# Output gate of an mLSTM layer computed between the steps of its prompt recurrence

## The diff under test

The two gate blocks leave the projection. A new class computes them inside the recurrence, in 4 blocks of 256 columns, 9 tiles each, 36 tiles in all; a tile is cut into 2 runs of 12 products. Four runs come before the first chunk, and the other 68 are spread over the 32 head pairs. The sigmoid is made as 0.5 tanh(z/2) + 0.5. The activations stay in memory through the recurrence. The gate's weights lie where x was, so that x is loaded again at the end of the recurrence, and w_out waits for each tile of it. The scores have one buffer instead of two, since the gate needs two banks of PSUM. The loops over chunks are unrolled on all engines. A chunk's result is stored at the second head pair of the next chunk.

```diff
+class OutGate:
+    W = CB // 2
+    BLOCKS = A_H * A_V // W
+    PARTS = 2
+    HALF = KC // PARTS
+    TILES = BLOCKS * NT
+    RUNS = TILES * PARTS
+    BANKS = 2
+    SLOTS = 3
+    EARLY = 4
...
+    def load(self, sp, p):
+        b, part = divmod(p, self.PARTS)
+        if p:
+            sp.wait_ge(self.split_done, p)
+        else:
+            sp.wait_ge(*self.x_read)
+        sp.dma_start(self.raw, self.wv[:, part * self.HALF:(part + 1) * self.HALF, b * self.W:(b + 1) * self.W]).then_inc(self.loaded, 16)
+
+    def split(self, pool, p):
+        b, part = divmod(p, self.PARTS)
+        ks = slice(part * self.HALF, (part + 1) * self.HALF)
+        if b >= 2 and part == 0:
+            pool.wait_ge(self.psum_ready, (b - 1) * NT)
+        pool.wait_ge(self.loaded, 16 * (p + 1))
+        round_high(pool, self.g, self.wh[b % 2][:, ks], self.raw).then_inc(self.high_sem, 1)
+        pool.wait_ge(self.high_sem, p + 1)
+        pool.tensor_tensor(self.wl[b % 2][:, ks], self.raw, f32(self.wh[b % 2][:, ks]), ALU.subtract).then_inc(self.split_done, 1)
...
+    def products(self, pe, r):
+
+        u, part = divmod(r, self.PARTS)
+        b, tile = divmod(u, NT)
+        if part == 0 and u >= self.BANKS:
+            pe.wait_ge(self.psum_used, u - self.BANKS + 1)
+        if tile == 0:
+            pe.wait_ge(self.split_done, self.PARTS * b + part + 1)
+        xs = slice(tile * P, (tile + 1) * P)
+        for k in range(part * self.HALF, (part + 1) * self.HALF):
+            pe.matmul(self.to(u), self.xth[:, k, xs], self.wh[b % 2][:, k], start=(k == 0), stop=False)
+            pe.matmul(self.to(u), self.xth[:, k, xs], self.wl[b % 2][:, k], start=False, stop=False)
+            ins = pe.matmul(self.to(u), self.xtl[:, k, xs], self.wh[b % 2][:, k], start=False, stop=(k == KC - 1))
+        if part == self.PARTS - 1:
+            ins.then_inc(self.psum_ready, 1)
+
+    def store(self, act, u):
+
+        k = u % self.SLOTS
+        act.wait_ge(self.psum_ready, u + 1)
+        if u >= self.SLOTS:
+            act.wait_ge(self.stored[k], u // self.SLOTS * 16)
+        act.activation(self.stage[:, k, :], self.to(u), ACT.Tanh, scale=0.5).then_inc(self.psum_used, 1)
+        act.wait_ge(self.psum_used, u + 1)
+        act.activation(self.stage[:, k, :], self.stage[:, k, :], ACT.Identity, scale=0.5, bias=self.half[:, :]).then_inc(self.halved, 1)
+        act.wait_ge(self.halved, u + 1)
+        act.dma_start(self.target(u // NT, u % NT, self.W), self.stage[:, k, :]).then_inc(self.stored[k], 16)
...
-        psc, pn = [s.ps(f'scores{n}', [P, 2, CB]) for n in range(2)], s.ps('num_p', [P, 2, CB])
+        psc, pn = s.ps('scores', [P, 2, CB]), s.ps('num_p', [P, 2, CB])
...
-        def chunks(engine, body, chain=None):
-            run(engine, N_C // SLOTS, lambda i: [body(SLOTS * i + slot, slot) for slot in range(SLOTS)], chain, peel_last=True, per=SLOTS * LINKS)
+        def chunks(body):
+            for i in range(N_C):
+                body(i, i % SLOTS)
+
+        def runs_by(unit):
+
+            return AHEAD + (gate.RUNS - AHEAD) * unit // UNITS
...
+                wait(sp, gate.psum_ready, gate.TILES)
+                for t in range(NT):
+                    sp.dma_start(g.x[:, t, :], g.x_tile(t)).then_inc(g.x_loaded[t], 16)
                 wait(sp, final_s, 16 * (A_PAIRS + 1))
...
-                    if j >= 2 or not below(i, 1):
-                        pe.wait_ge(st_done, u - 1)
+                    if j or not below(i, 1):
+                        pe.wait_ge(st_done, u)
...
                 def chunk(i, slot):
                     for j in range(A_PAIRS):
+                        first, *others = range(runs_by(unit(i, j)), runs_by(unit(i, j) + 1))
+                        gate.products(pe, first)
                         if j and exists(i + 1):
                             turn(i + 1, 1 - slot, j - 1)
                         ni, nslot, nj = ahead(i, slot, j, 1)
                         if exists(ni):
                             scores(ni, nslot, nj)
+                        for r in others:
+                            gate.products(pe, r)
                         numerator(i, slot, j)
+                for r in range(AHEAD):
+                    gate.products(pe, r)
...
-                        if j == A_PAIRS - 1 and exists(i - 1):
+                        for n in range(runs_by(u) // gate.PARTS, runs_by(u + 1) // gate.PARTS):
+                            gate.store(act, n)
+                        if j == 1 and exists(i - 1):
                             store(i - 1)
...
-                              [(0, 4, "store", lambda b, t: qkvo[t, :, b * CB:(b + 1) * CB]),
-                               (A_O0, 2, "sigmoid", lambda b, t: qkvo[t, :, A_O0 + b * CB:A_O0 + (b + 1) * CB])],
...
+                                  [(0, 4, "store", lambda b, t: qkvo[t, :, b * CB:(b + 1) * CB])],
...
```

More of the change, by code:

```diff
@@ L3 @@
 from contextlib import ExitStack, contextmanager
+from itertools import accumulate
 fp32 = mybir.dt.float32
@@ L484, with __init__ @@
 class FirstMemory:
[L487 to L491, removed]
+    def __init__(self, s, xth, xtl, low, gate_w):
+        self.xth, self.xtl = xth, xtl
+        ends = list(accumulate((0, 2 * D, D, Linear.BANKS * CB, KC * 2 * A_H)))
+        self.raw_b, self.gain, self.wide, gate_raw = (low[:, a:b] for a, b in zip(ends, ends[1:]))
+        self.gate_raw, self.gate_w = gate_raw.rearrange("p (k n) -> p k n", k=KC), gate_w
+        self.raw_a = s.sb("raw_a", [P, 2 * D])
         pairs = [[s.sb(f"w{i}{part}", [P, KC * CB], fp32r) for part in "hl"] for i in range(2)]
         self.w = [(h[:, :], l[:, :]) for h, l in pairs]
-        self.wide, self.gain = s.sb("wide", [P, Linear.BANKS * CB]), s.sb("gain", [P, D])
         self.bank = [s.ps(f"bank{i}", [P, CB]) for i in range(8)]
@@ L503, in __init__ @@
     def __init__(self, nc, g, s, mem, tag, w, segments, gates=None, own=None, made=None, then=None,
-                 raw_free=(), w_free=((), ()), banks_free=(), stage_free=(), guest=None):
-        self.stage_free, self.guest = stage_free, guest
+                 raw_free=(), w_free=((), ()), banks_free=(), stage_free=(), guest=None, late=None, x_again=False):
+        self.stage_free, self.guest, self.late, self.x_again = stage_free, guest, late, x_again
         self.g, self.mem, self.segments, self.gates, self.own, self.made, self.then = g, mem, segments, gates, own, made, then
@@ L581, in sp @@
                     self.guest.sp_in(sp)
+        if self.late:
+            self.late.early_sp(sp)
         if self.guest:
@@ L614, in pool @@
                     self.own.scale_gates(pool, t)
+        if self.late:
+            self.late.early_pool(pool)
     def pe(self, pe):
@@ L731, in dve @@
                     dve.wait_ge(self.psum_ready, u + 1)
+                    if self.x_again and b == 0:
+                        dve.wait_ge(self.g.x_loaded[t], 32)
                     xs = self.g.x[:, t, bl * CB:(bl + 1) * CB]
@@ L753, in dve, with __init__, place, to @@
             self.guest.dve(dve)
+class OutGate:
[8 more added lines that the diff above has]
+    EARLY = 4
+    def __init__(self, g, s, xth, xtl, w, target, x_read):
+        self.g, self.xth, self.xtl, self.target, self.x_read = g, xth, xtl, target, x_read
+        self.wv = w.rearrange("(k p) n -> p k n", p=P)
+        x, n = g.x[:, :, :].rearrange("p t d -> p (t d)"), KC * self.W
+        self.wh, self.wl = g.gate_high, g.gate_low
+        self.raw = x[:, 4 * n:4 * n + self.HALF * self.W].rearrange("p (k n) -> p k n", k=self.HALF)
+        names = ("loaded", "high", "split", "psum_ready", "psum_used", "halved")
+        self.loaded, self.high_sem, self.split_done, self.psum_ready, self.psum_used, self.halved = (s.sem(f"og_{n}") for n in names)
+        self.stored = [s.sem(f"og_stored{i}") for i in range(self.SLOTS)]
+    def place(self, s, banks):
+        self.bank = banks
+        self.stage = s.sb("og_stage", [P, self.SLOTS, self.W])
+        self.half = s.sb("og_half", [P, 1])
+    def to(self, u):
+        return self.bank[u % self.BANKS][:, 0:self.W]
+    def load(self, sp, p):
[14 more added lines that the diff above has]
+        pool.tensor_tensor(self.wl[b % 2][:, ks], self.raw, f32(self.wh[b % 2][:, ks]), ALU.subtract).then_inc(self.split_done, 1)
+    def early_sp(self, sp):
+        for p in range(self.EARLY + 1):
+            self.load(sp, p)
+    def early_pool(self, pool):
+        for p in range(self.EARLY):
+            self.split(pool, p)
+    def products(self, pe, r):
[22 more added lines that the diff above has]
+        act.dma_start(self.target(u // NT, u % NT, self.W), self.stage[:, k, :]).then_inc(self.stored[k], 16)
+    def all_stored(self, act):
+        for k in range(self.SLOTS):
+            act.wait_ge(self.stored[k], self.TILES // self.SLOTS * 16)
@@ L1189, in pe, with mlstm_prompt @@
             pe.matmul(self.p_s, self.chunks[:, :], self.g_head[:, :], start=True, stop=True).then_inc(self.turned, 1)
```

(78 more changed lines are left out.)

## The program it belongs to

```python
def mlstm_mixer(xn, w_in, b_i, b_f, g_head, w_out, c0, n0, m0):
    q, k, v, o, ig, fg = jnp.split(xn @ w_in, [...], axis=-1)
    ...
    (c, n, m), h = lax.scan(mlstm_chunk, (c0, n0, m0), (qc, kc, vc, li, lf))
    ...
    h = h * lax.rsqrt(jnp.mean(h * h, axis=-1, keepdims=True) + EPS)
    h = h.reshape(bsz, t, A_V_WIDTH) * g_head
    h = h * jax.nn.sigmoid(o)
    return h @ w_out, c, n, m

def mlstm_chunk(carry, blk):
    c, n, m = carry
    q, k, v, li, lf = blk
    ...
    s = jnp.einsum('bhtd,bhsd->bhts', q, k) * jnp.exp(dmat - m_t[..., None])
    num = g[..., None] * jnp.einsum('bhvd,bhtd->bhtv', c, q) + jnp.einsum('bhts,bhsv->bhtv', s, v)
    den = g * jnp.einsum('bhd,bhtd->bht', n, q) + jnp.sum(s, axis=-1)
    h = num / jnp.maximum(jnp.abs(den), jnp.exp(-m_t))[..., None]
    c_new = g_c * c + jnp.einsum('bhsv,bhsd->bhvd', ws[..., None] * v, k)
    ...
```

## The kernel as it stood

| | us |
|---|---|
| median of 3 runs | 3442.1 |
| lowest, highest | 3431.62, 3444.08 |
| the profiled execution | 3435.71, span 3434.2 |

### Its profile

How to read it: one execution, slowest core, us unless ns; L and a number is a source line. 1 busy time by engine, 2 the same in 40 slices (tenths; PEclk the granted TensorE clock), 3 DMA queues, 4 the chain that set the end, 5 groups by cost and what they waited for, 6 DMA issues and landing times. The chain is left out here.

```text
span 3434.2 us, 43265 instructions
## 1 busy us (share of the span) xinstructions
PE 3187.3 (93%) x17202; PEld 2740.8 (80%) x17202; DVE 1215.8 (35%) x1952; ACT 596.7 (17%) x1204; POOL 1200.0 (35%) x683
## 2 busy tenths in 40 slices
PE   7999775999999999989999869997699999999999
PEld 6788554799999999967788746665489999999998
DVE  3110456633232323346144065533343233222323
ACT  3111221210000000021121134443212000000000
POOL 4330234432333332324244046661242333343330
PEclk9999668999999999999999969999899999999999
DMA  4321535211111111112222133317531111111111
GB/s 136 106 78 55 153 94 159 80 37 38 38 60 46 39 37 37 43 39 89 74 94 86 50 102 89 92 38 281 198 129 37 37 37 37 46 52 49 37 37 55
DMA packets 186788, 259.18 MB, mean 75 GB/s; under 512 B 34292, under 2 KB 124248, under 8 KB 186664
## 3 DMA queue, kind: packets, MB, share of 16 engines
q1 hardware_dynamic: 154648, 190.60, 18.2%
q10 hardware_dynamic: 30096, 61.62, 5.0%
q0 software_dynamic: 1920, 5.24, 0.4%
HBM read 198.95 MB, written 50.48 MB: 73 GB/s over the span
## 5 line engine op out<-in xcount | busy, mean ns | idle before, releaser
L858 PE MATMUL A_bank<-A_xth,A_w 128*128 128x384 f32 x1056 | 353.0, 334 | 0.0
L858 PE MATMUL B_bank<-B_xth,B_w 128*128 128x384 f32 x1056 | 353.0, 334 | 0.0
L860 PE MATMUL B_bank<-B_xtl,B_w 128*128 128x384 f32 x1056 | 352.9, 334 | 0.0
L860 PE MATMUL A_bank<-A_xtl,A_w 128*128 128x384 f32 x1056 | 352.9, 334 | 0.0
L859 PE MATMUL B_bank<-B_xth,B_w 128*128 128x384 f32 x1056 | 352.8, 334 | 0.0
L859 PE MATMUL A_bank<-A_xth,A_w 128*128 128x384 f32 x1056 | 352.8, 334 | 0.0
L61 POOL TENSOR_TENSOR A_w1h<-A_raw_a,g_one 128x1024 fp32r<-128x1024 f32 (+1 forms) x43 | 102.6, 2387 | 552.4 <-PE A_bank L886 323.4
L642 PE MATMUL A_bank<-A_w1h,A_xth 128*128 128x512 f32 x576 | 225.4, 391 | 0.0
L644 PE MATMUL A_bank<-A_w1h,A_xtl 128*128 128x512 f32 x576 | 224.2, 389 | 0.0
L643 PE MATMUL A_bank<-A_w1l,A_xth 128*128 128x512 f32 x576 | 224.1, 389 | 0.0
L958 DVE TENSOR_TENSOR g_x<-B_bank,g_x 128x512 f32<-128x512 f32 x198 | 136.8, 691 | 209.8 <-PE B_bank L886 209.8
(11 more groups left out here) (444 smaller groups left out, 6568.3 us busy)
## 6 DMA issues: line engine op xcount, KB each, us to landing
frun_v<-in_cache_v_dram SPq DMA_DIRECT2D x8, 2048.0 KB, 8.8
qkvo<-A_wide ACTq DMA_DIRECT2D x54, 256.0 KB, 2.0
A_raw_a<-in_w_in_a_dram SPq DMA_DIRECT2D x24, 512.0 KB, 3.7
A_raw_b<-in_w_gu_dram SPq DMA_DIRECT2D x11, 1024.0 KB
A_raw_a<-in_w_down_dram SPq DMA_DIRECT2D x11, 1024.0 KB, 4.8
B_raw_b<-in_w_gu_dram SPq DMA_DIRECT2D x11, 1024.0 KB
B_raw_a<-in_w_down_dram SPq DMA_DIRECT2D x11, 1024.0 KB, 4.9
A_raw_a<-in_w_gu_dram SPq DMA_DIRECT2D x10, 1024.0 KB
```

What stands on the lines that cost most here:

```text
L858: pe.matmul(banks[j][:, :], h[:, f, k], xth[:, k, self.thirds[j]], start=(k == 0), stop=False)
L860: ins = pe.matmul(banks[j][:, :], h[:, f, k], xtl[:, k, self.thirds[j]], start=False, stop=(k == KC - 1))
```

## On the chip

The kernel now needs 0.96% less time.

| | before | after |
|---|---|---|
| median, us | 3440.29 (4 runs) | 3405.89 (4 runs) |
| lowest to highest, us | 3431.62 to 3444.08 | 3405.27 to 3407.74 |
| the profiled execution, us | 3435.71 | 3405.71, span 3404.2 |

The ratio after to before is 0.9904 (95% interval 0.9885 to 0.9924): 34 us less by the medians, where 26 us less was forecast, inside the stated range.

What follows compares the result with a forecast made beforehand. The prediction took the projection as bound by TensorE and the recurrence by a low clock and waits. Its terms, -97 + 54 + 16 = -27 us, led to 3416 us, range 3390 to 3442.

Steps and rivals of the forecast that it cites:

- the sum: Whole kernel: -97 us projection, +54 us recurrence, +16 us loading x again, giving -27 us.
- The projection gets shorter by 97 us: Input projection, bound by TensorE: 432 products of 512 columns leave at 0.225 us each, 97 us, all on the path.
- The recurrence grows by 54 us: Prompt recurrence: 104 us of gate products plus 73 us own work, about 190 us with start and waits, from about 138.
- the uncertain step: Recurrence: the denser product stream brings TensorE's clock up from a mean of 0.61, so both works total 177 us.
- The feared case: Recurrence: clock stays near 0.61, 177 us becomes 290, kernel near 3515 us; chance 0.14 of slower by over 0.5%.
- Filled waits: Recurrence, the experiments' theory 2: the gain is filled waits, or unrolled loops and the earlier store, whatever the clock; no chance given.
- The store was passed over: Recurrence: the store of a chunk's result was said to hide behind the products, with no term of its own.
- Loading x again: Before the running stage: reloading the 4.7 MB residual input takes 24 us at 197 GB/s, 16 us counted on the path.
- the three terms: Projection -97 us, recurrence +54 us, and the residual input loaded again ahead of the running stage +16 us.

## Afterwards

### Why the prediction was right

**The main cause.** The kernel went from 3440.3 to 3405.9 us because 97 us of products left a stage that TensorE fills and made the recurrence only 51 us longer, with 9 us lost on the way to the running stage, where x is loaded again. The same products take 103 us at the full clock; most of what comes back comes because they raise the clock for the recurrence's own work: its mean granted clock was 0.61 of full before and is 1.00 from its 23rd microsecond to its end after. With the same products put ahead of the recurrence instead of between its head pairs, the recurrence alone ran at 0.70 again, its end came 32.5 us later, and the kernel took 3429.0 us (3415.5 to 3439.7). So of the 34 us about 23 us (3429.0 less 3405.9; 13 to 31 by that kernel's interval) hang on the products' lying between the pairs. Most of the other 11 us is the earlier store of a chunk's result, which the sum had put at nothing (below).

**The projection gets shorter by 97 us: right.** 432 products of 512 columns at 0.225 us were forecast as 97 us; the projection's last product starts at 247.6 us instead of 344.5, 96.9 us earlier. TensorE had been busy for 30.00 of 30 us there before, so the products' price was the stage's.

**The recurrence grows by 54 us: right, 51 us, for the reason given and with some luck.** The forecast was 104 us of gate products and 73 us of its own work at the full clock, with 190 us in all, start-up gap included; 190.3 us were measured. The difference was taken from about 138 us, which makes 52 and not the 54 of the sum; the stretch before was 139.4 us. Measured are 0.119 us for a product of 256 columns (0.12 was estimated), 864 of them 103 us, and 186 us from the first gate product to the last state product. The luck is the store: with the gate moved and the store left at the fourth pair the stage took 196.3 us, 57 us more than before. The full-clock price of a head pair, read from the few stretches of the trace before that had that clock, 2.43 us, is what a pair costs now beside its gate products.

**The clock was the uncertain step, and it held.** The sum stood on the denser stream's bringing the clock up for the recurrence's own work. The feared case was a mean clock near 0.61, 3515 us. With only one run of 12 products per pair, and half of the gate left out, the clock of its trace was already 1.00 from 275 to 389 us, and the recurrence ended at 388.4 us. The products beyond that first run per pair gain next to nothing more: 36 more runs moved the end to 437.9 us, 49.5 us for 51 us of products.

**Filled waits were not the larger part.** That the products only fill idle time is the rival of the clock. With all of them put ahead of the recurrence, it had only 9 us of 113 without a busy TensorE; the rest of its excess over 73 us of own work, about 30 us, is the lower clock: a pair of 2.43 us took 4.26 us with no gap between its products. The two hang together, though: idle time came just before the clock fell. Where the recurrence stood bare, the lower clock then lasted up to 49.5 us of unbroken work; in the kernel with gate products between the pairs and the store put back, a wait of 2.27 us cost only 3.5 us of it.

**The store was passed over.** The prediction said only that the store of a chunk's result hides behind the products. It does where the change puts it. But the place had a worth of its own, which the sum put at nothing: with the store put back to the fourth pair, the rest as changed, VectorE waited for it five times, 18.4 us in all, and the kernel took 3413.8 us, 8 us longer; and the early store alone, in the kernel before, gave 11 us (ratio 0.9968, 0.9947 to 0.9988). So the gate's move by itself, which is what the sum priced, is worth 24 us with the store late in both kernels (3437.5 to 3413.8 us) and 21 us with it early in both (3426.5 to 3405.9 us), and the 34 us came out above the forecast because of the store. The row that shows it stood in the trace of before, 11.5 us of VectorE's waits for that store, the longest of them with TensorE idle for 6.99 us behind it.

**Loading x again: on the path as forecast, the size too large.** 16 us were counted on the path; the distance from the recurrence's end to the running stage's first product grew by 9.4 us. The issue of x took 4.7 us ahead of the running stage's load, and that load landed 9.7 us after its issue, against 3.7 us. The estimate took 197 GB/s, a rate from a stretch of the recurrence; from 438 to 463 us the mean was 268 GB/s. With the store early in both, the distance is 14.6 us without the load of x (the early store alone, 471.5 to 486.1 us) and 25.5 us with it, so that x costs nearer 11 us.

The errors of the three terms are small (0, -3 and -7 us) and go the same way, which makes 37 us at the running stage's start out of 27 us; by the medians it is 34 us.

What stays open: the loss on x was read from traces and not tried by itself. Nor were the unrolled loops, the single buffer of the scores and the sigmoid by tanh tried by themselves; the gate's move holds them too.

### What to carry to other kernels

A stage that is full of small products at the lower clock has two prices, and the trace often shows both: read the distance between two like instructions at either clock before pricing work that is to go into it. Large products put between the small ones can pay for part of themselves; here one run of 12 products for each head pair, 46 us in all, gave back 27 us, and everything beyond it cost nearly its full price, so that the rest could have been placed by other needs. A store from a single buffer is better issued early: two head pairs earlier gave 8 to 11 us here. Look for its landing in the waits of the engine that writes the buffer next.

### What was not expected of the hardware

In the kernel with all gate products ahead of the recurrence, TensorE was busy for 49.5 of 49.5 us (365.5 to 415.0) at a granted clock of 0.50, the lower level of 1.2 GHz. It had left 83 us of gate products at the full 2.4 GHz only 7 us earlier, and 3.5 us of these 7 were idle. Later in the same recurrence it was busy for 21.54 of 25 us at 1.00. The Trainium skill, page "TensorE: Matmul & The Clock Gate", section "Why this matters for your kernels", advises to keep the engine continuously busy for the full clock and to avoid idle gaps between bursts. This trace differs on the first point: work that is continuous by its records stayed at the lower level, and the measurement decides. It agrees with the second, since the clock fell behind idle time. Why the clock stays low so long under the recurrence's own products, and comes back sooner with gate products between them, no run here shows.

Kernels whose recurrence stands bare spread more from run to run: 3428.7 to 3442.7 us before, 3415.5 to 3439.7 us with the products ahead, 3416.3 to 3444.8 us with the early store alone, but 3405.3 to 3407.7 us after. The mean granted clock recorded with each run goes with it: with the early store alone it was 0.959 in the shortest run and 0.948 in the longest, with the products ahead 0.961 and 0.953, and after the change between 0.962 and 0.964 in all four. That the bare recurrence's clock rises at another place in each run would explain it; only one trace of each was taken, so the place is argued and not shown.
